# A chunked delta-rule scan: the inverse built from the transposed matrix, with transposes of the whole array

## The edit

The inverse X is kept transposed to before: it starts from the key products multiplied by a new mask (beta of the partner token, made by one matmul with a permutation "swap" in the stage ahead), no longer from L. With it the products of a level use L as it is, and the turn of L (32 matmuls, one copy) goes, as does the turn of the finished inverse at the round's end: the last addition writes its result directly. In each level the current inverse is transposed by four transposes of 128x128 for a tile, into a bank of its own (bank 4 for one lane, bank 6 for the other), in place of 32 matmuls with the 64x64 identity into the product's bank; those of both tiles are issued behind both tiles' products. The products of a level and the corrections use different halves of the banks. These two banks now also take the turned keys, the spread sums and the turned queries; bank 5 holds both the new values and the state's increment, so that the values wait for the state. The spread of the cumulative sums is one matmul of 128x512 on a product that GpSimd makes, in place of 16. The scaled keys are written over Y, so GpSimd makes them behind the last level's corrections, as the last thing of a round.

```diff
--- before.py
+++ after.py
...
+            act.wait_ge(paired, 1)
+            nc.scalar.copy(s.beta_pair, s.bank[5][:, 0:NT * G2].rearrange("p (t h) -> p t h", h=G2))
...
+            pe.wait_ge(sig_done, 1)
+            nc.tensor.matmul(s.bank[5][:, 0:NT * G2], s.swap, s.beta, start=True, stop=True).then_inc(paired, 1)
...
+    both = [s.pair[0].rearrange("p (b c) -> p b c", b=2), s.pair[1].rearrange("p (b c) -> p b c", b=2)]
+    turns, V, DS, O = [s.bank[4], s.bank[6]], s.bank[5][:, 0:256], s.bank[5][:, 256:512], s.bank[7]
...
-            def beta_masks(lane, k):
+            def sums(lane, k):
+
                 t = LANES[lane][k]
...
+                nc.gpsimd.tensor_tensor(blocks(s.BM[lane]), over_heads(s.tri64), spread_cols(s.g, t), ALU.mult).then_inc(sums_ready[lane], 1)
+
+            def decayed_masks(lane, k):
+                t = LANES[lane][k]
+                pool.wait_ge(spread[lane], k + 1)
                 nc.gpsimd.tensor_tensor(blocks(s.BM[lane]), over_heads(s.strict64), spread_cols(s.beta, t), ALU.mult).then_inc(beta_mask[lane], 1)
-
-            def decayed_masks(lane, k):
+                if k >= 1:
+                    pool.wait_ge(x_half[lane], k)
+                nc.gpsimd.tensor_tensor(blocks(s.B0[lane]), over_heads(s.level64[:, 0]), spread_cols(s.beta_pair, t), ALU.mult).then_inc(pair_mask[lane], 1)
                 pool.wait_ge(e_ready[lane], k + 1)
+                pool.wait_ge(pair_mask[lane], k + 1)
+                nc.gpsimd.tensor_tensor(s.B0[lane], s.B0[lane], s.E[lane], ALU.mult).then_inc(b0_ready[lane], 1)
                 pool.wait_ge(beta_mask[lane], k + 1)
-                nc.gpsimd.tensor_tensor(s.BM[lane], s.BM[lane], s.E[lane], ALU.mult).then_inc(be_ready[lane], 1)
+                nc.gpsimd.tensor_tensor(s.BM[lane], s.BM[lane], s.E[lane], ALU.mult).then_inc(bm_ready[lane], 1)
...
             def keys(lane, k):
+
                 t = LANES[lane][k]
-                if k >= 1:
-                    pool.wait_ge(w_done[lane], 4 * k)
+                pool.wait_ge(zy_done[lane], 4 * LEVELS * (k + 1))
                 kk = s.qkv_tm[:, t, 256:512].rearrange("p (h a) -> p h a", h=4).unsqueeze(1).to_broadcast([P, 2, 4, HEAD])
-                nc.gpsimd.tensor_tensor(blocks(s.kg[lane]), kk, spread_cols(s.beta_eg, t), ALU.mult).then_inc(kg_ready[lane], 1)
+                nc.gpsimd.tensor_tensor(blocks(s.Y[lane]), kk, spread_cols(s.beta_eg, t), ALU.mult).then_inc(kg_ready[lane], 1)
...
                     step_rows(k)
                 for lane in (0, 1):
                     if has(lane, k + 1):
-                        beta_masks(lane, k + 1)
                         decayed_masks(lane, k + 1)
-            for p in range(4, len(STEPS)):
-                step_rows(p)
+                if k == 4:
+                    for p in range(4, len(STEPS)):
+                        step_rows(p)
+                for lane in (0, 1):
+                    if has(lane, k):
+                        keys(lane, k)
             windows(0)
             windows(1)
...
             def turned_out(lane, k, m):
-                act.wait_ge(y_ready[lane], LEVELS * k + m)
-                nc.scalar.copy(s.Z[lane].rearrange("p (d c) -> p d c", d=2), both[lane][:, :, 256:512]).then_inc(z_ready[lane], 1)
-
...
+                act.wait_ge(z_turned[lane], LEVELS * k + m)
+                if m >= 2 or k >= 1:
+                    act.wait_ge(zy_done[lane], 4 * (LEVELS * k + m - 1))
+                nc.scalar.copy(s.Z[lane], turns[lane]).then_inc(z_ready[lane], 1)
...
             def first_inverse(lane, k):
-                dve.wait_ge(l_half[lane], k + 1)
-                dve.wait_ge(l_ready[lane], k + 1)
-                nc.vector.tensor_tensor(blocks(s.X[lane]), blocks(s.L[lane]), over_heads(s.level64[:, 0]), ALU.mult).then_inc(x_half[lane], 1)
+
+                dve.wait_ge(b0_ready[lane], k + 1)
+                dve.wait_ge(gram[lane], 4 * (k + 1))
+                for odd in (0, 1):
+                    ins = nc.vector.tensor_tensor(head_pairs(s.X[lane], odd), products(lane, odd, 1), head_pairs(s.B0[lane], odd), ALU.mult)
+                ins.then_inc(x_half[lane], 1)
                 dve.wait_ge(x_half[lane], k + 1)
                 nc.vector.tensor_tensor(cols8(s.X[lane]), cols8(s.X[lane]), s.ident64.unsqueeze(1).to_broadcast([P, 8, HEAD]), ALU.add).then_inc(x_ready[lane], 1)
...
             def masked(lane, k, m):
                 dve.wait_ge(lx_done[lane], 4 * (LEVELS * k + m))
-                if m == 1:
-                    dve.wait_ge(l_turned[lane], 4 * (k + 1))
-                ps = both[lane][:, :, 0:256].rearrange("p d (h j) -> p d h j", h=4)
-                for r in dirs:
-                    ins = nc.vector.tensor_tensor(blocks(s.L[lane])[:, r], ps[:, r], s.level64[:, m, r].unsqueeze(1).to_broadcast([P, 4, HEAD]), ALU.mult)
-                ins.then_inc(y_ready[lane], 1)
+                if m == 1 and k >= 1:
+                    dve.wait_ge(w_done[lane], 4 * k)
+                mask = s.level64[:, m].rearrange("p d j -> p (d j)").unsqueeze(1).unsqueeze(1).to_broadcast([P, 2, 2, P])
+                nc.vector.tensor_tensor(s.Y[lane].rearrange("p (c a n) -> p c a n", c=2, a=2), both[lane][:, :, 0:256].rearrange("p c (a n) -> p c a n", a=2),
+                                        mask, ALU.mult).then_inc(y_ready[lane], 1)
 
             def improved(lane, k, m):
                 dve.wait_ge(zy_done[lane], 4 * (LEVELS * k + m))
-                dve.wait_ge(x_ready[lane], (LEVELS + 1) * k + m)
-                x = s.X[lane].rearrange("p (d c) -> p d c", d=2)
-                nc.vector.tensor_tensor(x, x, both[lane][:, :, 0:256], ALU.add).then_inc(x_ready[lane], 1)
+                dve.wait_ge(x_ready[lane], LEVELS * k + m)
+                x = s.X[lane].rearrange("p (e q j) -> p q e j", q=2, j=HEAD)
+                nc.vector.tensor_tensor(x, x, both[lane][:, :, 256:512].rearrange("p q (e j) -> p q e j", j=HEAD), ALU.add).then_inc(x_ready[lane], 1)
...
+            def solved(lane, k):
+
+                t = LANES[lane][k]
+                dve.wait_ge(zy_done[lane], 4 * LEVELS * (k + 1))
+                dve.wait_ge(x_ready[lane], LEVELS * (k + 1))
+                for r in dirs:
...
+                    ins = nc.vector.tensor_tensor(shape(step_half(s.ZF, t)[:, r]), shape(s.X[lane][:, r * 256:(r + 1) * 256]), ps, ALU.add)
+                ins.then_inc(t_ready[lane], 1)
...
                 for lane in here:
+                    first_inverse(lane, k)
                     lower(lane, k)
                     attention(lane, k)
-                for lane in here:
-                    first_inverse(lane, k)
                 for m in range(1, LEVELS + 1):
                     for lane in here:
                         masked(lane, k, m)
-                    if m == 2 and has(0, k + 1):
-                        differences(0, k + 1)
-                    if m == 3 and has(1, k + 1):
-                        differences(1, k + 1)
...
                     for lane in here:
-                        improved(lane, k, m)
+                        if m < LEVELS:
+                            improved(lane, k, m)
+                        else:
+                            solved(lane, k)
+                    if m <= 2 and has(m - 1, k + 1):
+                        differences(m - 1, k + 1)
...
             def spread_sums(lane, k):
-                t = LANES[lane][k]
+
                 pe.wait_ge(qk_ready[lane], k + 1)
-                for b in range(8):
-                    for c in chunks:
-                        g = s.g[rows(c), t, b:b + 1].to_broadcast([HEAD, HEAD])
-                        mm = nc.tensor.matmul(staging[rows(c), b * HEAD:(b + 1) * HEAD], g, s.tri64[rows(c), b // 4], start=True, stop=True)
-                        if b == 7:
-                            mm.then_inc(spread[lane], 1)
+                pe.wait_ge(sums_ready[lane], k + 1)
+                nc.tensor.matmul(turns[lane], s.block, s.BM[lane], start=True, stop=True).then_inc(spread[lane], 1)
 
...
+            def level_products(lane, k, m):
+
+                if m == 1:
+                    pe.wait_ge(l_ready[lane], k + 1)
+                    pe.wait_ge(att_ready[lane], k + 1)
+                pe.wait_ge(x_ready[lane], LEVELS * k + m)
+                X, L = blocks(s.X[lane]), blocks(s.L[lane])
+                for a in range(2):
                     for r in dirs:
-                        for c in chunks:
-                            mm = nc.tensor.matmul(bank[lane][r][rows(c), h * HEAD:(h + 1) * HEAD], L[rows(c), r, h, :], s.ident64[rows(c)], start=True, stop=True)
-                            if h == 3:
-                                mm.then_inc(l_turned[lane], 1)
...
+            def inverse_turned(lane, k, m):
                 if m == 1:
-                    pe.wait_ge(lt_ready[lane], k + 1)
-                X, LT = blocks(s.X[lane]), blocks(s.LT[lane])
-                for h in range(4):
-                    for r in dirs:
```

(153 more changed lines are left out.)

58 lines of the change are left out of this document (22 added, 36 removed).

## The computation

```python
def _gated_delta_chunked(q, k, v, g, beta, s0):
    ...
    g = jnp.cumsum(g.reshape(b, h, n, c), axis=-1)
    ...
    decay = jnp.where(causal, jnp.exp(jnp.where(causal, g[..., :, None] - g[..., None, :], 0.0)), 0.0)
    kb = k * beta[..., None]
    lmat = jnp.where(strict, jnp.einsum('bhnid,bhnjd->bhnij', kb, k) * decay, 0.0)
    a = lmat + jnp.eye(c, dtype=F32)
    u = lax.linalg.triangular_solve(a, v * beta[..., None], left_side=True, lower=True, unit_diagonal=True)
    w = lax.linalg.triangular_solve(a, kb * jnp.exp(g)[..., None], left_side=True, lower=True, unit_diagonal=True)
    attn = jnp.einsum('bhnid,bhnjd->bhnij', q, k) * decay
    q_dec = q * jnp.exp(g)[..., None]
    k_dec = k * jnp.exp(g[..., -1:] - g)[..., None]
    g_last = jnp.exp(g[..., -1])

    def step(state, xs):
        u_c, w_c, attn_c, q_c, k_c, gl_c = xs
        v_new = u_c - jnp.einsum('bhik,bhkv->bhiv', w_c, state)
        o_c = jnp.einsum('bhik,bhkv->bhiv', q_c, state) + jnp.einsum('bhij,bhjv->bhiv', attn_c, v_new)
        state = state * gl_c[..., None, None] + jnp.einsum('bhik,bhiv->bhkv', k_c, v_new)
        return state, o_c
```

## Baseline

| | us |
|---|---|
| median of 3 runs | 1805.83 |
| lowest, highest | 1802.16, 1807.4 |
| the profiled execution's own time | 1807.76 |
| its span in the trace | 1806.0 |

### Profiler output for the unedited kernel

One profiled execution on the slowest core, in us unless ns is written; L12 is line 12 of the kernel. 1 busy time (PEld: TensorE's weight loads), 2 busy tenths in 40 slices (PEclk: granted clock), 3 DMA queues, 4 the chain that ended last, 5 costly groups with the idle time before them and its releaser, 6 DMA issues. The chain is left out here.

```text
span 1806.0 us, 35848 instructions
## 1 busy us (share of the span) xinstructions
PE 1484.5 (82%) x15686; PEld 1247.8 (69%) x15686; DVE 800.7 (44%) x1233; ACT 606.5 (34%) x984; POOL 258.2 (14%) x233
## 2 busy tenths in 40 slices
PE   6599999966998967778399963799999999999940
PEld 1499999854786256668245540789998999889940
DVE  0511343153554345554323352545556464554625
ACT  2611211054666233322211110445344443444411
POOL 0400000001441043324700004100000000000012
PEclk9699999987999979999699966899999999999975
DMA  8210010017453510000142245466656666566436
GB/s 314 76 44 24 24 40 32 30 30 163 142 173 123 177 33 4 5 4 5 37 181 70 81 146 135 152 211 243 219 204 253 212 231 230 202 245 218 177 128 233
DMA packets 124721, 237.16 MB, mean 131 GB/s; under 512 B 30578, under 2 KB 48754, under 8 KB 124562
## 3 DMA queue, kind: packets, MB, share of 16 engines
q1 hardware_dynamic: 110164, 184.50, 31.7%
q0 software_dynamic: 9792, 33.57, 5.0%
q10 hardware_dynamic: 4608, 16.78, 2.3%
HBM read 196.34 MB, written 34.28 MB: 128 GB/s over the span
## 5 line engine op out<-in xcount | busy, mean ns | idle before, releaser
L2311 PE MATMUL psum<-hgT_high,unit_high 128*128 128x256 f32 x1024 | 290.5, 284 | 2.0 <-ACT hgT_high L2221 2.0
L2312 PE MATMUL psum<-hgT_low,unit_high 128*128 128x256 f32 x1024 | 290.5, 284 | 0.0
L2313 PE MATMUL psum<-hgT_high,unit_low 128*128 128x256 f32 x1024 | 290.4, 284 | 0.0
L2266 DVE TENSOR_TENSOR unit_low<-arena,unit_high 128x2048 fp32r<-128x2048 f32 x96 | 214.3, 2287 | 78.9 <-ACT unit_high L2215 78.9
L2215 ACT CAST unit_high<-arena 128x2048 fp32r<-128x2048 f32 x96 | 177.3, 1917 | 68.3 <-PEq L2638 57.7
L2311 PEld LDWEIGHTS psum<-hgT_high,unit_high 128*128 128x128 f32 x1024 | 197.2, 193 | 3.0 <-ACT hgT_high L2221 2.4
L2312 PEld LDWEIGHTS psum<-hgT_low,unit_high 128*128 128x128 f32 x1024 | 197.3, 193 | 0.6
L2313 PEld LDWEIGHTS psum<-hgT_high,unit_low 128*128 128x128 f32 x1024 | 197.3, 193 | 0.0
L588 PE MATMUL psum<-w_high,hT_high 128*128 128x256 f32 (+3 forms) x504 | 143.2, 284 | 11.7 <-DVE w_low L545 11.7
L588 PE MATMUL psum<-w_high,hT_low 128*128 128x256 f32 (+3 forms) x504 | 143.5, 285 | 0.0
L588 PE MATMUL psum<-w_low,hT_high 128*128 128x256 f32 (+3 forms) x504 | 143.3, 284 | 0.0
(11 more groups left out here) (283 smaller groups left out, 2782.5 us busy)
## 6 DMA issues: line engine op xcount, KB each, us to landing
arena<-in_w_gate SPq DMA_DIRECT2D x32, 1024.0 KB, 9.4
arena<-in_w_up SPq DMA_DIRECT2D x32, 1024.0 KB, 5.4
arena<-in_w_down SPq DMA_DIRECT2D x32, 1024.0 KB, 8.1
arena<-in_w_ada SPq DMA_DIRECT2D x12, 2048.0 KB, 10.8
slot_rows<-arena ACTq DMA_DIRECT2D x32, 512.0 KB, 4.5
arena<-in_rpb_table SPq DMA_DIRECT2D x192, 48.0 KB, 2.0
arena<-in_x_sample SPq DMA_DIRECT2D x16, 512.0 KB, 11.9
w_whole<-in_w_in SPq DMA_DIRECT2D x8, 1024.0 KB, 5.4
```

What stands on the lines that cost most here:

```text
L2266: nc.vector.tensor_tensor(s.unit_low[j % UNIT_X], s.unit_x[j % UNIT_X], s.unit_high[j % UNIT_H].bitcast(F32), ALU.subtract).then_inc(low_d ...
L2311: nc.tensor.matmul(out, w[0], x[0], start=first, stop=False)
L2312: nc.tensor.matmul(out, w[0], x[1], start=False, stop=False)
L2313: return nc.tensor.matmul(out, w[1], x[0], start=False, stop=last)
```

## On the chip

New time over old: 0.9887, so faster.

The changed kernel takes 1785.33 us (median of 4 runs, 1783.49 to 1787.21) against 1806.62 us for the kernel before, a ratio of 0.9887 with a 95% interval of 0.9866 to 0.9908: 21 us faster. The forecast was 1788 us. The profiled execution took 1783.83 us, its span is 1781.9 us; that of the kernel before has a span of 1806.0 us, 24.1 us more.

What follows compares the result with a forecast made beforehand. The prediction took GpSimd's serial pooling windows to set the stage's end, and copies and masks in each level to hold the rounds. Four rounds save 28 us, less 4, less 6: about 18 us faster, 1788 us, range 1768 to 1802.

Steps and rivals of the forecast that it cites:

- GpSimd's windows set the end of the stage, and cost 6 us: End of the scan's stage: serial pooling windows on GpSimd set it, and start 6 us later behind the last tile's keys.
- four rounds save 7 us each: First four scan rounds: 6 us from five levels and 1 us at the round's end, 28 us in all.
- 6 of the 7 us: Five levels of a round: copy beside the masks, masks behind 32 matmuls and not 64, 1.2 us a level.
- a round's head, where VectorE makes the matrices, stays about as long: Start of each scan round: VectorE's making of the matrices was to take about the same time, so no gain there.
- the new waits on shared banks take off 4 us: Four scan rounds: new waits on the shared banks were to take 4 us off the 28 us saved.
- 28 less 4 less 6: Whole sum: four rounds' gain, less the new waits on shared banks, less the windows' later start, about 18 us.
- the last round gains nothing: Last scan round: held by the chain of state steps, whose values now wait for the state, so no gain.

## Afterwards

### Why the time came out as forecast, and for another reason

**The main cause.** In large part the scan's rounds were bound by the supply of instructions to TensorE, and the change has a third fewer of them. In the kernel before, TensorE stopped 25 times in the first four rounds, 0.2 to 1.6 us each and 21.3 us in all, where it waited for no other engine, and only at multiples of about 126 matmul rows (256 instructions with the loads). Each stop ended 1.2 to 1.6 us behind the landing of a 16 KB packet of the queue that brings instructions. The three middle rounds took 3.9 to 4.1 us for each 256 instructions. While it runs, TensorE goes through 32 matmul rows and 32 loads in 0.46 us, 256 in 1.84 us, twice as fast as they came. The changed kernel has 1900 instructions in such a round where 2830 were, its stops are 3.6 us, and four rounds take 147.4 us and not 174.9.

Runs with more instructions tell what these cost only roughly. With 224 instructions added to each of the first four rounds of the kernel before, in time in which TensorE waited for VectorE, the three middle rounds grew by 1.8, 3.9 and 2.4 us, at the same 3.8 to 4.1 us for 256, and the time rose by 15.8 us (ratio 1.0087). In two of these rounds the next products started no later than without the additions, so there it isn't their own time that is seen. Of the 8.1 us in four rounds 2.5 are longer or further stops; the rest isn't tied to the supply (in the second round the granted clock was also lower, 0.93 and not 0.96). With 384 instructions added to each of these rounds of the changed kernel the stops came back, 13.2 us and not 3.6, and the time rose by about 6.5 us. What shows the cause is the stops and the packets.

A wait taken away alone gave nothing. With the kernel before left as it was but for one wait, whose removal made the second level of the first two rounds 2.3 us shorter each, the time stayed (ratio 0.9991): the third level of the second round was 1.1 us longer, 0.9 of it a stop, and the stops 1 us more in all.

The Trainium skill, "Runtime: NRT & Kernel Launch", section "Instruction fetch mechanics", has instructions fetched by the sequencer through a DMA queue in blocks of 16 KiB, 256 instructions. The trace agrees: 22 packets and 0.36 MB for 5709 instructions of TensorE in two rounds of the kernel before. The page also has the cost of a block's end mostly hidden, since instructions are dispatched slower than they are filled in. Here the measurement differs: for matmuls of 64x64 it was a stop at about half of the blocks' ends, 0.2 to 1.6 us each, 22.7 us in all.

**That GpSimd's windows set the end of the stage, and cost 6 us: right.** They end at 871.34 us (892.24 before), 20.9 us earlier, and the kernel is 21 us faster. They start 42.07 us behind the last round's head and not 35.85: 6.2 us lost. GpSimd waits 3.67 us for the last level's corrections and makes the last tile's keys in 1.04 us; the other 1.6 us are the step rows ahead of them, which come later. With the last tile's keys in a free buffer 3.4 us of it came back in the trace, and the median fell by 2.4 us, which the intervals don't hold apart.

**That four rounds save 7 us each: the size was right (7.6, 6.7, 6.9 and 6.3 us), the reason wrong, and that the two agree is luck.** The forecast put 6 of the 7 us down to the copy of the turned inverse no longer standing behind the masks, and to the masks following half as many matmuls, 1.2 us in each level. This step failed, and the supply of instructions had no term in the sum. With the copy made to wait for the masks again the time rose by 2 us, not by 12. In the changed kernel the copies still wait 99.4 us, now for the transposes: these end later than the masks. The masks behind half as many matmuls weren't tried by themselves, but the levels show no 1.2 us each. With the stops taken off, the third and fourth levels of the four rounds last 42.7 us before and 43.4 us after. With each tile's transposes put back right behind its own products the time didn't move (0.9886 against 0.9887). The saving isn't spread evenly either. In the second round, from first mask to first mask, the first level is 1.4 us longer (the next tile's keys and sums stand in it), the second 3.6 us and the fourth 2.9 us shorter. The trace of the kernel before had shown the stops. These rows of it (640 to 862 us) have what waited for what, the us in all, the times and the longest; L1586 are the turns of the inverse, L1598 the corrections:

```profile
PE psum L1586 <- issue: 9.1, 8, 1.6
PE psum L1598 <- issue: 7.6, 10, 1.4
```

The program has no wait at all between the products and the turns, and one for the corrections only at the head of their string.

**That a round's head, where VectorE makes the matrices, stays about as long: wrong.** From the head's first VectorE instruction to the first mask the four rounds take 24.3 us and not 28.9, with no stop in either: 1.2 us less each.

**That the new waits on shared banks take off 4 us:** not measured by itself. The whole came out near the forecast because 27.5 us saved in four rounds, less 6.2 us lost at the windows and 0.6 us by which the first round starts later, is 20.7 us (the windows' end came 20.9 us earlier), where the forecast had 28 less 4 less 6.

**That the last round gains nothing: right.** 40.76 and 41.03 us. It has 172 matmul rows fewer, and only 0.8 us of stops before. That the chain of its state steps holds it, whose values now wait for the state, is argued and not tried.

**What stays open.** 17.7 of the 27.5 us are stops that went. The other 9.8 us can be placed, in four rounds together and with the stops taken off: the heads are 4.6 us shorter, the first levels (each from its first mask to the next level's) 4.6 us longer, the second levels 6.9 us shorter, the third and fourth together 0.7 us longer, the last levels up to the next head 3.6 us shorter. The second levels fit with the wait that was removed alone from the kernel before (2.3 us in each of the first two rounds). Which of the other changes made the rest wasn't tried: the turns of L and of the finished inverse that are left out, the one matmul for the sums, the bank of its own for each tile.

### What to carry to other kernels

Where TensorE runs long strings of small matmuls, count its instructions, and look for stops put down to "issue" at even distances of about 126 rows, each shortly behind the landing of a packet of the instruction queue. Where they are many, try fewer instructions before waits and orders. The count alone isn't enough: the last round of the kernel before also lasts 4.1 us for each 256 instructions, with only 0.8 us of stops. One transpose of the whole array (2 instructions in the trace) in place of four matmuls of 64x64 (16) is such a cut even though it takes TensorE about the same time: four transposes 0.43 us, the 16 matmuls that they stand for 0.46 us. And a helper's work at the end of a stage (here the windows on GpSimd) should wait for no more than it needs: what comes ahead of it in program order moves the end of the stage.

### What the runs showed of the hardware that wasn't expected

- The supply of instructions as above: blocks of about 256, stops that end 1.2 to 1.6 us behind the landing of a packet, and 3.5 to 4.3 us from the end of one stop to the end of the next where stops follow on each other (757.13, 761.45, 765.06, 768.66, 772.15 us), against 1.84 us to run a block.
- The granted clock falls where TensorE waits for VectorE at a round's head. In the changed kernel, second round:

```profile
684.40:688.00 3.60, 1.85 (x64) 1.71 (x64) 3.20 (x8) 0.00 (x0) 1.93 (x3) 0.53 0.02 5
688.00:691.00 3.00, 3.00 (x24) 2.36 (x16) 0.69 (x1) 1.17 (x2) 2.92 (x6) 0.50 0.00 0
```

  Here it is at 0.50, 1.2 GHz of 2.4, after TensorE had been idle for 2.1 and 1.7 us, and eight transposes take 1.97 us against 1.09 us in the next level. With 96 more matmuls in that idle time (the round there starts 1.3 us later) the stretch has:

```profile
684.40:688.00 3.60, 2.37 (x145) 2.09 (x137) 3.57 (x11) 0.00 (x0) 1.25 (x2) 1.00 0.02 5
```

- Matmuls of 64x64x4 that all go to one quadrant take 70 ns a row, those of 64x64x64 that change quadrant with each matmul 14 ns. The granted clock was 0.83 in the former, so the quadrant isn't the only difference.
